# Eight experts: code of ScalarE and VectorE written out per expert, and four buffers for the modulation weights

## The chip, the cores and the metric

The kernel runs on one core of one Trainium2 chip. The metric is the device time of one execution in microseconds (us), lower is better. A core has five engines that run side by side, each with its own instruction stream: TensorE (PE) for matrix products, VectorE (DVE), ScalarE (ACT), GpSimd (POOL) and SyncE (SP), which here only issues transfers (DMAs). They meet at semaphores. Each engine has a sequencer that fetches its code from memory and executes loops, branches and waits.

## The reference, cut to what matters

Two layers of a decoder, 512 tokens of width 1024, float32. Layer 0 ends in a dense SwiGLU, layer 1 in eight experts of which each token takes two.

```python
for layer in range(DEPTH):
    mod = c_act @ w_mod[layer] + b_mod[layer]
    shift1, scale1, gate1, shift2, scale2, gate2 = ...split(mod, 6)
    h = x * (1.0 + scale1) + shift1
    y = _hybrid_mixer(h, w_in[layer], ..., w_o[layer], cos, sin)   # starts with z = h @ w_in, 1024 -> 2470
    x = _layer_norm(ALPHA * x + (1.0 + gate1) * y, ...)
    h = x * (1.0 + scale2) + shift2
    if layer % 2 == 0:
        y = _swiglu(h, ffn_w_gate[j], ffn_w_up[j], ffn_w_down[j])  # hidden width 2816
    else:
        y = _moe_swiglu(h, router_w[j], exp_w_gate[j], exp_w_up[j], exp_w_down[j])
    x = _layer_norm(ALPHA * x + (1.0 + gate2) * y, ...)

def _swiglu(x, wg, wu, wd):
    return (jax.nn.silu(x @ wg) * (x @ wu)) @ wd
# _moe_swiglu: the two largest of x @ w_router choose a token's experts, their softmax weighs them;
# y[token] = sum over its two experts of weight * _swiglu(row, wg[e], wu[e], wd[e]), hidden width 3584
```

How many rows an expert gets depends on the data: the kernel reads the counts while it runs.

## The kernel before, in words

**Products.** A float32 product is made of three products in a rounded format. Weights come in units of 512 KB (128 x 1024 elements) through a ring of RING = 6 buffers: SP loads RAW, ACT rounds it to WH (round_unit, L185), DVE takes the rest, RAW - WH, to WL (rest_unit, L191), and PE multiplies high by high, high by low and low by high. PE gives a unit back through unit_used, DVE hands one over through split, ACT through rounded.

**Modulation.** The rows of w_mod are summed by DVE: mod_sum (L346 to L358) adds CACT[k] times a 128 x 1024 block MODW to MACC, eight blocks for one sum q. POOL loads the blocks (mod_load, L307 to L324) into two buffers, each again once the sum that read it has ended (modw_used). PE reduces MACC over the partitions (mod_reduce, L361 to L371), DVE takes the result (mod_take, L373 to L381). This is done beside w_in, whose five chunks of 512 columns have four units each: in a chunk c that MOD_WHEN names, DVE makes four splits, then the eight sums, then mod_take, and PE reduces at the chunk's end.

**Dense FFN.** swi_pe (loop at L772), swi_act (L806) and swi_dve (L843) have a hardware loop (Fori) each, a pass of which covers 256 columns of the hidden width.

**Experts.** expert (L1261 to L1266) is one Fori over the eight experts on PE, ACT and DVE. At its head the count is read, and by_width (L1244 to L1253) is a tree of If and Else that leads to one of seven bodies, for 128 to 512 rows. The body for 128 rows is narrow_pe, narrow_act (L946) or narrow_dve (L984), again with a Fori inside; the others are wide ones. After it come units_ahead (L1257), which prepares AHEAD = 6 units of the next expert, and the copy of the result y from the PSUM banks: ACT copies the left half to NYT (one block of 128 rows) or YT (more), L1570, DVE the right half, L1775, ACT waits for both and issues the store to expert_rows, L1576. Then comes the jump that closes the If, and the jump back to the loop's head. POOL has a loop of its own that loads the rows of the next expert (XG, L1398 to L1408). block_scale and block_split prepare those rows, transposed, for PE.

In this run the counts lead to bodies of 128, 128, 128, 224, 448, 128, 128 and 128 rows. On the time line w_in of layer 0 stands at 50 to 190 us, the dense FFN at 420 to 804, w_in of layer 1 at 839 to 986, the experts at 1254 to 2803 (the joins between them near 1385, 1525, 1665, 1900, 2400, 2540 and 2680), and the last layer norm to the end.

## Time and profile before

| | |
|---|---|
| median of 3 runs | 2861.69 us (2854.57 to 2865.99) |
| the profiled execution, by the same clock | 2860.84 us |
| its span | 2859.2 us |
| PE busy | 2417.9 us, 85% |
| DVE busy | 1661.1 us, 58% |
| ACT busy | 1218.4 us, 43% |
| POOL busy | 279.7 us, 10% |
| mean DMA rate | 182 GB/s |
| mean granted TensorE clock | 0.918 |

The span is that of the profiled core from its first to its last instruction; the profiled execution's own time is 1.6 us longer. Busy shares are averages over stages with different limits: what holds PE up is seen from its waits, and a clock of 1.00 is 2.4 GHz, 0.50 is 1.2 GHz.

### The profile page before, as it was taken

The numbers are of one execution on the slowest core, as the hardware profiler recorded it, in microseconds if no ns is written. First come the engines' busy times: TensorE is split into PE (matmuls) and PEld (weight loads), VectorE is DVE, ScalarE is ACT, GpSimd is POOL, SyncE is SP. The second block draws the span as 40 slices with busy tenths as digits, with TensorE's granted clock in tenths as the row PEclk, the third lists the DMA queues.
The fourth block names the chain that finished last, engine by engine and source line by source line (L and its number), as shares of the span: only waits on it lengthen the run. The fifth ranks groups of instructions, "written<-read, shape, count | busy, mean of one in ns | idle before, by whom it ended". The sixth has DMA issues, their size and how long they took to land. (4 is left out here: it accounts for less than half of the span.)

```text
span 2859.2 us, 36159 instructions
## 1 busy us (share of the span) xinstructions
PE 2417.9 (85%) x12114; PEld 2054.6 (72%) x12115; DVE 1661.1 (58%) x1864; ACT 1218.4 (43%) x1638; POOL 279.7 (10%) x283
## 2 busy tenths in 40 slices
PE   4878689999968786859898969977999996989892
PEld 4667568777756675648686869976999885868681
DVE  5544656644375446549797945543333334979795
ACT  2234422222131255337686744432222223868682
POOL 1130018500002300010000000000000000000004
PEclk9988889999989898879999989987999997999996
DMA  7646114432126401059898956652333324989893
GB/s 283 217 125 246 43 59 148 154 95 88 59 90 206 121 30 59 30 200 375 300 377 313 370 190 195 195 171 61 100 106 104 102 88 145 373 300 376 293 378 127
DMA packets 231571, 521.34 MB, mean 182 GB/s; under 512 B 18060, under 2 KB 43762, under 8 KB 231408
## 3 DMA queue, kind: packets, MB, share of 16 engines
q1 hardware_dynamic: 211248, 448.47, 45.7%
q0 software_dynamic: 18496, 64.80, 7.1%
q10 hardware_dynamic: 1664, 6.29, 0.6%
q8 instruction: 54, 0.88, 0.1%
q14 instruction: 109, 0.89, 0.1%
HBM read 488.05 MB, written 29.36 MB: 181 GB/s over the span
## 5 line engine op out<-in xcount | busy, mean ns | idle before, releaser
L191 DVE TENSOR_TENSOR WL<-RAW,WH 128x1024 fp32r<-128x1024 f32 (+1 forms) x802 | 993.2, 1262 | 582.2 <-ACT WH L185 552.7
L185 ACT CAST WH<-RAW 128x1024 fp32r<-128x1024 f32 (+1 forms) x802 | 826.3, 1051 | 811.1 <-PE PS L1028 273.8
L873 PE MATMUL PS<-WH,HTH 128*128 128x512 f32 x672 | 272.1, 405 | 61.2 <-DVE WL L191 42.6
L1028 PE MATMUL PS<-HTH,WH 128*128 128x224 f32 (+1 forms) x896 | 290.9, 325 | 14.1 <-DVE HTL L224 6.2
L1028 PE MATMUL PS<-HTH,WL 128*128 128x224 f32 (+1 forms) x896 | 289.7, 323 | 0.0
L1028 PE MATMUL PS<-HTL,WH 128*128 128x224 f32 (+1 forms) x896 | 289.5, 323 | 0.0
L873 PE MATMUL PS<-WH,HTL 128*128 128x512 f32 x672 | 267.3, 398 | 0.0
L873 PE MATMUL PS<-WL,HTH 128*128 128x512 f32 x672 | 267.2, 398 | 0.0
L873 PEld LDWEIGHTS PS<-WH,HTH 128*128 128x128 f32 x672 | 129.7, 193 | 90.4 <-DVE WL L191 46.8
L1028 PEld LDWEIGHTS PS<-HTH,WH 128*128 128x128 f32 x896 | 172.4, 192 | 24.6 <-issue 17.0
L1028 PEld LDWEIGHTS PS<-HTH,WL 128*128 128x128 f32 x896 | 172.5, 193 | 7.5
L1028 PEld LDWEIGHTS PS<-HTL,WH 128*128 128x128 f32 x896 | 172.3, 192 | 7.6
L1832 PE MATMUL PS<-WH,HTH 128*128 128x512 f32 (+1 forms) x320 | 131.7, 411 | 31.3 <-DVE WL L191 26.0
L747 PE MATMUL PS<-HTH,WH 128*128 128x512 f32 x352 | 139.2, 396 | 12.8 <-PE PS L761 6.8
L873 PEld LDWEIGHTS PS<-WH,HTL 128*128 128x128 f32 x672 | 129.5, 193 | 28.3
L873 PEld LDWEIGHTS PS<-WL,HTH 128*128 128x128 f32 x672 | 129.9, 193 | 26.3
L747 PE MATMUL PS<-HTH,WL 128*128 128x512 f32 x352 | 138.2, 393 | 0.0
L747 PE MATMUL PS<-HTL,WH 128*128 128x512 f32 x352 | 138.0, 392 | 0.0
L358 DVE SCALAR_TENSOR_TENSOR MACC<-MODW,CACT,MACC 128x1024 f32<-128x1024 f32 x64 | 82.2, 1284 | 88.4 <-DMA MODW<-in_w_mod 86.6
L1832 PE MATMUL PS<-WL,HTH 128*128 128x512 f32 (+1 forms) x320 | 129.4, 404 | 0.0
L1832 PE MATMUL PS<-WH,HTL 128*128 128x512 f32 (+1 forms) x320 | 128.7, 402 | 0.0
L1398 POOL DMA_DIRECT2D XG<-expert_rows x8 | 4.6, 572 | 1130.6 <-PE PS L243 1124.6
(276 smaller groups left out, 4248.6 us busy)
## 6 DMA issues: line engine op xcount, KB each, us to landing
RAW<-in_exp_w_gate SPq DMA_DIRECT2D x224, 512.0 KB, 5.3
RAW<-in_exp_w_up SPq DMA_DIRECT2D x224, 512.0 KB, 5.2
RAW<-in_exp_w_down SPq DMA_DIRECT2D x224, 512.0 KB, 5.0
MODW<-in_w_mod POOLq DMA_DIRECT2D x80, 512.0 KB, 4.2
RAW<-in_w_in SPq DMA_DIRECT2D x32, 512.0 KB, 5.1
expert_rows<-ZERO SPq DMA_DIRECT2D x4, 4096.0 KB, 28.1
RAW<-in_ffn_w_gate SPq DMA_DIRECT2D x22, 512.0 KB, 3.9
RAW<-in_ffn_w_up SPq DMA_DIRECT2D x22, 512.0 KB, 3.8
```

Source lines behind the costliest of these rows:

```text
L185: eng.copy(WH[s][:, 0:n], RAW[s][:, 0:n]).then_inc(rounded, 1)
L191: eng.tensor_tensor(WL[s][:, 0:n], RAW[s][:, 0:n], WH[s][:, 0:n].bitcast(fp32), SUB).then_inc(split, 1)
L358: eng.scalar_tensor_tensor(out=MACC[q % 2][:, :], in0=rows[:, :], scalar=CACT[:, k:k + 1], in1=MACC[q % 2][:, :], op0=MUL, op1=ADD).then_i ...
L747: ins = eng.matmul(PS[:, 2 * w + fc, :], wt[s][:, o:o + P], xt[:, k, :], start=(k == 0 and j == 0), stop=(k == DC - 1 and j == 2))
L873: ins = eng.matmul(PS[:, w, :], xt[:, k, 0:P], wt[s][:, kk * 512:(kk + 1) * 512], start=(k == 0 and j == 0), stop=(k == DC - 1 and j == 2))
L1028: ins = eng.matmul(o, wt[s][:, f:f + P], xt[:, k, 0:N], start=(k == 0 and j == 0 and (not small or fc % 2 == 0)), stop=(k == DC - 1 and j ...
L1398: pool.dma_start(XG[:, 0:1, :], xv[:, ds(4 * e, 1), :]).then_inc(rows_in, 16)
L1832: ins = pe.matmul(PS[:, c % 2 * 4 + i, 0:n], ht[:, k, i * P:(i + 1) * P], wt[s][:, kk * n:(kk + 1) * n], start=(k == 0 and j == 0), stop=( ...
```

## The change

1. MODW has four buffers: the two in OA, the second row of GB, and TMP (from where the modulated rows of h1 have been split on; the load into it waits for te_l). Where sums run beside other users of these places, two are used. In w_in DVE makes two sums behind each of a chunk's four splits, and no longer eight behind the fourth.
2. The dense FFN's loops on PE, ACT and DVE, and those inside the 128-row bodies on ACT and DVE, are written out (Python's range for Fori).
3. On ACT and DVE each expert has its own code, one after the other, and by expert_forms three bodies instead of seven, for 128, 256 and 512 rows. PE keeps its Fori over the experts and its seven bodies.
4. y in blocks: PE transposes the last block first and block 0 last. ACT and DVE copy the blocks above 0 inside the body, ACT stores them (y_more). Block 0 is copied to Y0 behind the join of the If, once for all forms (y_copy(…, 0, …)). POOL, whose loop is written out, stores Y0 two of its turns later (y_first), behind the loads for expert e + 1 and e + 2.
5. At the end of a 128-row body PE adds two products of zeros of 128 columns, which raise y_t, instead of a bare sem_inc. The last expert leaves out preparing rows for a next one.

The order of instructions on DVE in a chunk of w_in of layer 0, before, from the first split to the second of the eight sums; WL, RAW and WH are ring buffers, MACC_103 the sum, MODW_105 and 106 its blocks:

```order
L191 TENSOR_TENSOR WL_64<-RAW_52,WH_58 128x1024 [waits rounded]
L191 TENSOR_TENSOR WL_65<-RAW_53,WH_59 128x1024 [waits rounded]
L191 TENSOR_TENSOR WL_66<-RAW_54,WH_60 128x1024 [waits rounded]
L191 TENSOR_TENSOR WL_67<-RAW_55,WH_61 128x1024 [waits rounded]
L358 SCALAR_TENSOR_TENSOR MACC_103<-MODW_105,CACT,MACC_103 128x1024 [waits modw_used,modw_ready0,macc_init0]
L358 SCALAR_TENSOR_TENSOR MACC_103<-MODW_106,CACT,MACC_103 128x1024 [waits modw_used,modw_ready1]
```

and the same splits and sums after:

```order
L193 TENSOR_TENSOR WL_64<-RAW_52,WH_58 128x1024 [waits rounded]
L372 SCALAR_TENSOR_TENSOR MACC_103<-MODW_105,CACT,MACC_103 128x1024 [waits modw_used,modw_ready0,macc_init0]
L372 SCALAR_TENSOR_TENSOR MACC_103<-MODW_106,CACT,MACC_103 128x1024 [waits modw_used,modw_ready1]
L193 TENSOR_TENSOR WL_65<-RAW_53,WH_59 128x1024 [waits rounded]
L372 SCALAR_TENSOR_TENSOR MACC_103<-MODW_107,CACT,MACC_103 128x1024 [waits modw_used,modw_ready2]
L372 SCALAR_TENSOR_TENSOR MACC_103<-MODW_108,CACT,MACC_103 128x1024 [waits modw_used,modw_ready3]
L193 TENSOR_TENSOR WL_66<-RAW_54,WH_60 128x1024 [waits rounded]
```

Six of the eight sums now stand between the splits and two behind the fourth; the second, third and fourth split have two, four and six sums ahead of them that stood behind them, and the blocks come from four buffers instead of two.

ACT at the end of a 128-row body before, from the last prepared unit to the jump that closes the If:

```order
L185 CAST WH_61<-RAW_55 128x1024 [waits unit_used]
L1259 UNCONDITIONAL_BRANCH
L1564 REGISTER_ALU
L1569 ISA [waits unit_used]
L1570 COPY NYT<-PS 128x512 [waits y_stored]
L1573 REGISTER_ALU
L1576 ISA [waits y_out,y_out_dve]
L1576 DMA expert_rows<-NYT 128x1024
L1250 UNCONDITIONAL_BRANCH
```

That jump goes 1193 rows forward to the loop's end, from where a jump back over 1310 rows leads to the loop's head, where the count is read and the tree is entered (TMP, the next rows' scaled columns, WH a unit):

```order
L1264 ISA
L1265 TENSOR_LOAD CNT
L1265 ISA x2
L1250 COMPARE_AND_BRANCH
L292 ISA
L182 ISA [waits te_scaled]
L184 ISA [waits raw_ready4]
L185 ACT_TABLE_LOAD
L185 CAST WH_62<-RAW_56 128x1024 [waits unit_used]
```

The same place after, at the end of one expert's 128-row body; the jump goes over the two other bodies, 228 rows:

```order
L187 CAST WH_58<-RAW_52 128x1024 [waits unit_used,raw_ready0]
L187 CAST WH_59<-RAW_53 128x1024 [waits unit_used,raw_ready1]
L187 CAST WH_60<-RAW_54 128x1024 [waits unit_used,raw_ready2]
L187 CAST WH_61<-RAW_55 128x1024 [waits unit_used,raw_ready3]
L1275 UNCONDITIONAL_BRANCH [waits y_out]
```

and where it arrives, behind the end of the 512-row body (the first three rows, of which the 128-row path has none), Y_139 being Y0:

```order
L1307 COPY YT<-PS 128x512 [waits y_more_stored,y_transposed] x3
L1623 DMA expert_rows<-YT 128x3x1024 [waits y_out_dve,y_out]
L1277 UNCONDITIONAL_BRANCH
L1307 COPY Y_139<-PS 128x512 [waits y_first_stored,y_transposed]
L1295 TENSOR_LOAD CNT
L1295 ISA x2
L1275 COMPARE_AND_BRANCH
L187 CAST WH_62<-RAW_56 128x1024 [waits te_scaled,unit_used,raw_ready4]
```

Copy and store have left the place ahead of the jump; the copy alone stands behind it, and from it the code runs on into the next expert's count and first rounding, without a jump back and without a table load. On DVE the copy stands 286 rows behind the jump.

The diff, cut; waits that only change a semaphore's name are left out:

```diff
-        MODW = [at(f"MODW{i}", [P, D], fp32, oa_at + 4096 * (2 + i)) for i in range(2)]
+        MODW = [at(f"MODW{i}", [P, D], fp32, o) for i, o in enumerate((oa_at + 8192, oa_at + 12288, gb_at + 4096, tmp_at))]
...
-        NYT = at("NYT", [P, 1, D], fp32, arena + 22528)
+        Y0 = at("Y0", [P, 1, D], fp32, arena + 22528)
...
+        MODW_AT = {}
+        for m in range(2 * DC, 12 * DC):
+            slot = m % 2 if 6 <= m // DC < 8 else m % 4
+            earlier = [n for n in MODW_AT if MODW_AT[n][0] == slot]
+            MODW_AT[m] = slot, len(earlier) + 1, max(earlier, default=2 * DC - 1)
...
-                eng.wait_ge(modw_used, m - 1)
-                eng.dma_start(MODW[m % 2][:, :], w_mod[l, :, k, s * D:(s + 1) * D]).then_inc(modw_ready[m % 2], 16)
+                slot, _, earlier = MODW_AT[m]
+                eng.wait_ge(modw_used, earlier + 1)
+                if slot == 3:
+                    eng.wait_ge(te_l, TE["h1", l] + 8)
+                eng.dma_start(MODW[slot][:, :], w_mod[l, :, k, s * D:(s + 1) * D]).then_inc(modw_ready[slot], 16)
...
-        def mod_sum(eng, q):
-
-            eng.wait_ge(macc_init[q % 2], 16 * (q // 2 + 1))
-            for k in range(DC):
+        def mod_sum(eng, q, ks=range(DC)):
+
+            if 0 in ks:
+                eng.wait_ge(macc_init[q % 2], 16 * (q // 2 + 1))
+            for k in ks:
                 m = 8 * q + k
                 if q < 2:
                     eng.wait_ge(mod_first[m % RING], 16 * (m // RING + 1))
+                    rows = RAW[m % RING]
                 else:
-                    eng.wait_ge(modw_ready[m % 2], 16 * (m // 2 - 7))
-                rows = RAW[m % RING] if q < 2 else MODW[m % 2]
+                    slot, count, _ = MODW_AT[m]
+                    eng.wait_ge(modw_ready[slot], 16 * count)
+                    rows = MODW[slot]
...
-            with eng.Fori(1, sw.G) as g:
+            for g in range(1, sw.G):
...
-            eng.sem_inc(y_t, 4)
+            for h in range(2):
+                ins = eng.matmul(PS[:, 4 + h, 0:P], ZERO[:, 0:P], ZERO[:, 0:P], start=False, stop=True,
+                                 skip_group_check=True)
+            ins.then_inc(y_t, 4)
...
-            with eng.If(e < NE - 1):
-                for j in range(AHEAD):
-                    part(eng, SWI_BASE[1] + j, EXP_D * (e + 1))
+            for j in range(AHEAD if e < NE - 1 else 0):
+                part(eng, SWI_BASE[1] + j, EXP_D * (e + 1))
...
+        def expert_forms(eng, e, engine_body):
+            count = eng.value_load(CNT[0:1, e:e + 1], min_val=0, max_val=T)
+            sw = Exp(SWI_BASE[1], e)
+            by_width(eng, count, lambda N: engine_body(sw, e, N), [P, 2 * P, T])
+
+        def y_copy(eng, e, sb, h):
+
+            r = TC - 1 - sb
+            eng.wait_ge(y_t, 4 * e + r + 1)
+            if e:
+                eng.wait_ge(y_more if sb else y_first, 16 * e)
+            dst = YT[:, sb - 1, h * 512:(h + 1) * 512] if sb else Y0[:, 0, h * 512:(h + 1) * 512]
+            src = PS[:, 4 + sb % 2 * 2 + h, :]
+            (eng.tensor_copy(dst, src) if h else eng.copy(dst, src)).then_inc(y_outv if h else y_out, 1)
+
+        def y_skip(eng, e, n, done):
+
+            eng.wait_ge(done, 4 * e + 4)
+            eng.sem_inc(done, n)
...
+            for e in range(NE + 2):
+                if e < NE:
+                    count = pool.value_load(CNT[0:1, e:e + 1], min_val=0, max_val=T)
...
+                if e >= 2:
+                    pool.wait_ge(y_out, 4 * (e - 2) + 8)
+                    pool.wait_ge(y_outv, 4 * (e - 2) + 8)
+                    pool.dma_start(xv[:, 4 * (e - 2):4 * (e - 2) + 1, :], Y0[:, :, :]).then_inc(y_first, 16)
...
-                yt = NYT if N == P else YT
-                for sb in range(blocks):
-                    if N == P:
-
-                        act.wait_ge(unit_used, used_at(sw.last(3)))
-                    else:
-                        act.wait_ge(y_t, 4 * e + sb + 1)
-                    if sb == 0:
-
-                        act.wait_ge(y_st, CLEARED + 16 * e)
-                    ins = act.copy(yt[:, sb, 0:512], PS[:, 4 + sb % 2 * 2, :])
-                    ins.then_inc(y_out, 1 if sb < blocks - 1 else 5 - blocks)
-
-                act.wait_ge(sem("y_out_dve"), 4 * e + 8)
-                act.wait_ge(y_out, 4 * e + 8)
+                if N == P:
+                    y_skip(act, e, 3, y_out)
+                    act.sem_inc(y_more, 16)
+                    return
+                if N < T:
+                    y_skip(act, e, 2, y_out)
+                more = range((N - 1) // P, 0, -1)
+                for sb in more:
+                    y_copy(act, e, sb, 0)
+                act.wait_ge(y_out, 4 * e + 7)
+                act.wait_ge(y_outv, 4 * e + 7)
                 yv = ybuf.rearrange("(b p) d -> p b d", p=P)
-                act.dma_start(yv[:, ds(4 * e, blocks), :], yt[:, 0:blocks, :]).then_inc(y_st, 16)
-            expert(act, body)
+                act.dma_start(yv[:, 4 * e + 1:4 * e + 1 + len(more), :], YT[:, 0:len(more), :]).then_inc(y_more, 16)
+
+            for e in range(NE):
+                expert_forms(act, e, body)
+                y_copy(act, e, 0, 0)
...
-                    for q in MOD_WHEN[l, c]:
-                        mod_sum(dv, q)
+                        for q in MOD_WHEN[l, c]:
+                            mod_sum(dv, q, range(2 * u, 2 * u + 2))
...
+                    y_skip(dv, e, 3, y_outv)
+                    return
+                if N < T:
+                    y_skip(dv, e, 2, y_outv)
+                for sb in range((N - 1) // P, 0, -1):
+                    y_copy(dv, e, sb, 1)
+
+            dv.sem_inc(y_outv, 4)
+            for e in range(NE):
+                expert_forms(dv, e, body)
+                y_copy(dv, e, 0, 1)
...
+                for sb in range(blocks - 1, -1, -1):
+                    r = TC - 1 - sb
+                    if N > 2 * P and r >= 2:
+                        pe.wait_ge(y_out, 4 * e + 3 + r)
+                        pe.wait_ge(y_outv, 4 * e + 3 + r)
                     for k in range(DC):
                         ins = pe.transpose(PS[:, 4 + sb % 2 * 2 + k // 4, k % 4 * P:(k % 4 + 1) * P],
                                            ACC[:, k, sb * P:(sb + 1) * P], ident)
-                    ins.then_inc(y_t, 1 if sb < blocks - 1 else 5 - blocks)
+                    ins.then_inc(y_t, 5 - blocks if sb == blocks - 1 else 1)
```

## Rows read from the trace of the kernel before

**Rows 1.** the page's first line

```profile
span 2859.2 us, 36159 instructions
```

**Rows 2.** window, length, PE, PEld, DVE, ACT, POOL, clock, DMA share, GB/s

```profile
2565.00:2660.00 95.00, 95.00 (x428) 77.97 (x427) 88.48 (x81) 75.65 (x79) 0.00 (x0) 1.00 1.01 374
```

**Rows 3.** PE's waits (total, times, longest) and timeline (start, length) at joins

```profile
PE PS L873 <- DVE WL L191: 42.6, 4, 13.2
...
1401.05 0.80 PE L873 MATMUL PS<-WH,HTH 128*128 128x512 f32 x1 [7.31 <-DVE WL L191]
...
PE PS L873 <- PEq L293: 2.0, 1, 2.0
...
2553.54 0.80 PE L873 MATMUL PS<-WH,HTH 128*128 128x512 f32 x1 [10.97 <-DVE WL L191]
```

**Rows 4.** sequencers, L1250 and L1264, 2534 to 2551: ns, first to last start

```profile
L1250 DVEq COMPARE_BRANCH  x2: 47/48/50, 2536.4 to 2548.5; - x2
L1250 ACTq COMPARE_BRANCH  x2: 34/36/38, 2539.7 to 2549.5; - x2
...
L1264 DVEq ALU_OP  x1: 40/40/40, 2540.3 to 2540.3; - x1
...
L1264 ACTq ALU_OP  x1: 35/35/35, 2545.6 to 2545.6; - x1
...
L1264 DVEq FUSED_REGOPS  x1: 62/62/62, 2547.7 to 2547.7; - x1
L1264 ACTq FUSED_REGOPS  x1: 56/56/56, 2548.8 to 2548.8; - x1
```

**Rows 5.** timeline of ACT, 2532 to 2557 us

```profile
2531.29 4.88 ACT L185 CAST WH<-RAW 128x1024 fp32r<-128x1024 f32 x5
...
2549.89 1.28 ACT L185 ACT_TABLE_LOAD   x1 [13.24 <-ACTq L293]
```

**Rows 6.** waits of PE, 50 to 986 us

```profile
PE PS L366 <- DVE MACC L358: 8.3, 2, 6.6
...
PE PS L747 <- PE PS L761: 6.8, 9, 0.8
...
PE PS L370 <- DVE MACC L358: 5.4, 4, 1.6
```

**Rows 7.** costliest groups and DMA issues of the page

```profile
L191 DVE TENSOR_TENSOR WL<-RAW,WH 128x1024 fp32r<-128x1024 f32 (+1 forms) x802 | 993.2, 1262 | 582.2 <-ACT WH L185 552.7
...
L358 DVE SCALAR_TENSOR_TENSOR MACC<-MODW,CACT,MACC 128x1024 f32<-128x1024 f32 x64 | 82.2, 1284 | 88.4 <-DMA MODW<-in_w_mod 86.6
...
MODW<-in_w_mod POOLq DMA_DIRECT2D x80, 512.0 KB, 4.2
```

**Rows 8.** waits of PE at other joins; branches near 1667

```profile
PE PS L229 <- ACT TMP L217: 19.2, 2, 18.9
...
PE PS L1028 <- DVE HTL L224: 3.7, 1, 3.7
...
PE PS L873 <- PEq L293: 13.1, 1, 13.1
...
PE PS L1028 <- DVE ESIL L1152: 4.5, 1, 4.5
...
L1250 DVEq COMPARE_BRANCH  x3: 43/50/56, 1666.8 to 1668.8; - x3
```

**Rows 9.** busy by window behind three waits, and the second of these waits

```profile
2554.00:2559.00 5.00, 5.00 (x13) 3.84 (x13) 3.95 (x4) 4.97 (x7) 0.00 (x0) 0.50 0.80 269
1898.00:1903.00 5.00, 5.00 (x47) 5.00 (x47) 3.45 (x6) 5.00 (x11) 0.00 (x0) 1.00 0.84 293
81.30:84.70 3.40, 3.40 (x10) 2.62 (x9) 3.40 (x3) 0.00 (x0) 0.00 (x0) 0.50 0.93 295
...
1897.17 0.36 PE L1041 MATMUL PS<-EHH,WH 128*128 128x224 f32 x1 [1.47 <-DVE EHL L1156]
```

**Rows 10.** chain of waits, at its end

```profile
2804.51 2.95 DMA expert_rows<-NYT
```

More of the change, by code:

```diff
@@ L293, in no_more @@
                 eng.sem_inc(s, DC)
-        modw_ready = [sem("modw_ready0"), sem("modw_ready1")]
+        modw_ready = [sem(f"modw_ready{i}") for i in range(4)]
+        MODW_AT = {}
[3 more added lines that the diff above has]
+            MODW_AT[m] = slot, len(earlier) + 1, max(earlier, default=2 * DC - 1)
         mod_first = [sem(f"mod_first{i}") for i in range(RING)]
@@ L338, in mod_sum_pool @@
             m = 8 * q + k
[L339 to L340 removed]
+            slot, count, _ = MODW_AT[m]
+            w = MODW[slot][:, :]
+            eng.wait_ge(modw_ready[slot], 16 * count)
             eng.tensor_tensor(w, w, CACT[:, k:k + 1].to_broadcast([P, D]), MUL).then_inc(modw_scaled, 1)
@@ L805, in swi_act @@
             body(1, True)
-            with eng.Fori(2, sw.G) as g:
+            for g in range(2, sw.G):
                 body(g, False)
@@ L842, in swi_dve @@
             body(1, True)
-            with eng.Fori(2, sw.G) as g:
+            for g in range(2, sw.G):
                 body(g, False)
@@ L945, in narrow_act @@
             body(1, True)
-            with eng.Fori(2, sw.G) as g:
+            for g in range(2, sw.G):
                 body(g, False)
@@ L983, in narrow_dve @@
             body(1, True)
-            with eng.Fori(2, sw.G) as g:
+            for g in range(2, sw.G):
                 body(g, False)
@@ L1219, in swi_load @@
             gu(sw.unit0, 0)
-            with eng.Fori(1, sw.G) as g:
+            for g in range(1, sw.G):
                 gu(lambda j: sw.unit(g, j), g)
@@ L1766, in body @@
                 units_ahead(dv, e, rest_unit)
[L1767 to L1779 removed]
+                if N == P:
+                    y_skip(dv, e, 3, y_outv)
[8 more added lines that the diff above has]
+                y_copy(dv, e, 0, 1)
             def ready(i):
```

85 lines of the change are left out of this document (40 added, 45 removed).

## The prediction

> **What bounds the kernel now.** I read the waits of TensorE first, then what its sequencer and those of ScalarE and VectorE do at the places with the long waits, then the DMA share. The core's span is 2859.2 us [rows 1], of which I look for what PE waits. Inside an expert of 128 rows nothing waits: over 95 us of one, PE is busy for all 95, DVE for 88.5, ACT for 75.7, at full clock, and the DMA share is 1.01 [rows 2]. So time is lost between the experts. PE has its first six units of the next expert (units_ahead) and stops at the seventh, for a split of DVE: four times, 42.6 us in all; the first of these waits, 7.31 us, and one of the later ones, 10.97, stand by themselves [rows 3].
>
> The sequencers say why. At the join near 2540 us DVE's takes the jump that closes its If at 2536.4 and stands at the loop's end at 2540.3; it jumps back and reads the loop's head at 2547.7. ACT's jumps at 2539.7 (it first waits for DVE's copy, to issue the store), arrives at 2545.6, and is at the head at 2548.8 [rows 4]. Two long jumps each: 3.9 and 7.4 us on DVE, 5.9 and 3.2 on ACT, 5.1 in the mean. ACT then loads a table, 1.28 us, after 13.24 us of idleness [rows 5], and only then rounds unit seven. (The branches stand on L1250 and L1264; a MOVE or FUSED_REGOPS at a loop's head is its first instruction.)
>
> The Trainium skill (Runtime: NRT & Kernel Launch, Instruction fetch mechanics) says that prefetch is purely sequential and that a taken branch out of the pages at hand waits for a DMA; by that rule the trace agrees that such jumps are what is paid here.
>
> In w_in the end of a chunk is late. PE waits for the sums over MODW before it may reduce them: 8.3 us in two waits and 5.4 in four, 13.7 together [rows 6]; the 64 sums, 1.284 us each, stood 86.6 us for their rows, as two buffers let a load start only when a sum has ended, and POOL's 512 KB lands 4.2 us later [rows 7].
>
> **Four buffers, two sums behind each split: -13.5.** A chunk's eight sums are 8 x 1.284 = 10.3 us of DVE, its splits 4 x 1.26 [rows 7], some 5. With four rows loaded when a chunk begins, split, two sums, split, two sums ends near 8 us; the fifth row, asked for after the first sum (2.5), is there near 7.5, before its turn at 8.6. All sums end near 15 us; PE's 96 products take 96 x 95 / 428 = 21.3 by their rate in rows 2, 23 with the slow start of rows 9. PE needs a new split every 5.9 us and gets one every 3.8. The chunk-end waits go but for 0.05 each. What is late next is mod_take and the first split of the next chunk, which stay behind PE's reduction: nothing is gained there, nor at the fifth chunk, where no sums are. POOL's order of loads is as before; the fourth buffer lies in TMP and is waited for once per layer behind the last h1 split, before PE's chunk begins. Bounds: a gain of all 13.7, or a loss of 10 (third rival).
>
> **Dense FFN without loops: -4.5.** PE loses 6.8 us in nine trips in waits for a product of its own, 0.75 each [rows 6], over ten trips 7.5. The register step, the branch and the computed wait go; the wait for its own last product stays. Bounds 0 and 7.5; I take 0.45 each. ACT and DVE have idle time there, and PE hides what they save.
>
> **Copies behind the join, code per expert.** Now a sequencer makes one jump per join, over two other forms (228 rows of the order on ACT, 286 on DVE) instead of 1193 forward and 1310 back on ACT. It makes it as soon as the last split is handed over, since neither copy nor store stands before it; POOL stores Y0 later, behind loads that it has already issued, and the next copy of Y0 is an expert away. No table load stands at a join. Worked at the join shown: DVE jumps at 2536.4 as now [rows 4], lands 5.1 later at 2541.5, copies, reads the count and has its waits behind it after 1.3 (my estimate from ACT's way from 2548.8 at the head to its table load at 2549.9, and some more for DVE), and splits unit seven in 1.2: 2544.0. PE ends unit six at 2553.54 - 10.97 = 2542.6 [rows 3]. Left: 1.4. ACT is ahead of that: its last rounding starts, and its sequencer is free, at 2535.2 (2531.29 + 4 x 4.88 / 5, rows 5), 5.1 for the jump, 1.1 for count and waits, 1.1 to round: 2542.5.
> - first join: 9.6 of such a wait goes, and this one is 7.3 long since PE's own jump held it for 2.0 just before [rows 3]: -7.3
> - the other three (42.6 - 7.3 = 35.3): each leaves 1.4: -31.1
> - to the expert of 224 rows: PE waits 19.2 for ACT's scaled rows [rows 8]. ACT is spared a long jump (5.1), the table load (1.3) and what it waited for DVE's copy before its own jump (2535.2 to 2539.7 above, some 4): 10.4. DVE is spared the long jump alone, 5.1, and comes last after that. The jump over one form in the tree stays; DVE made it, with another branch, between 1666.8 and 1668.8 [rows 8], 1.9. I take -8, between the two.
> - to the expert of 448 rows: PE's own jumps through its tree stay. Behind them 3.7 us wait for DVE [rows 8], and a shorter wait for ACT stands there too; both now come before PE; the chain of eight scale-and-split pairs remains: -4
> - from 448 rows to 128: 13.1 us at PE's own sequencer [rows 8], unchanged: 0. PE's program is not unrolled there.
>
> Bounds for a jump over two forms: 1.9, the short jump's, and 7.4, the longest; I take 5.1, the mean of the four.
>
> **Clock: -6.7.** After the 11 us wait PE runs its next 5 us at a granted clock of 0.50; after a wait of 1.5 us that ends at 1897 it is 1.00 [rows 9]. These are 1.2 and 2.4 GHz, so such a stretch of 5.5 us costs 2.7. The first join's goes (the 2.0 us stop at PE's own jump stays, with its own stretch); of three others I count half, 4.0.
>
> **What it adds: +3.** ACT and DVE take 256 for 224 and 512 for 448 columns. PE covers that but for the product it waits on, 4.5 us [rows 8]; an eighth to a seventh of it and of one more like it: +1 (0 to 2). Two 128-column products per 128-row expert, at 95 / 428 = 0.22 us for 512 columns [rows 2]: 12 x 0.06 = 0.7. The last Y0 store is POOL's: its 512 KB takes 4.2 us [rows 7] where ACT's took 2.95 on the chain [rows 10]: +1.3. The skill's page (DMA: Bandwidth & Descriptors, Latency and other measured facts) has about 1 us to the first byte on POOL's path against 0.6 on ACT's; that alone would be +0.4.
>
> **Sum.** 13.5 + 4.5 + 7.3 + 31.1 + 8 + 4 + 6.7 = 75.1, less 3.0: -72.1. The profiled execution took 2860.8 us by the clock of the times, 0.9 under the median of 2861.7. 2860.8 - 72.1 = 2788.7, on the median's level 2789.6; I say 2790. Own range of this case: 2779 to 2801.
>
> **Rivals.**
> - *The jump is short enough to be nearly free* (1.9 us or less). For it: the short jump in rows 8, and 228 rows are far fewer than 1193. Against: it crosses twice as many rows as that one. Then three waits of 1.4 go (4.2), the other half of the clock (4.0), 3 at the 224 join: 2779. If the chunk starts in w_in also keep their clock, which now drops to 0.50 for 3.4 us [rows 9] at seven chunk starts, 1.7 each, 12 more: 2767. By the skill's rule of the two pages a jump inside them costs nothing, which is this case.
> - *The long jump stays long and the expert starts behind.* At 7.4 each, 3.7 is left at three joins (+6.9), the half clock stays (+4.0), and the 224 join gives 2.3 less for the long jump and 5.5 less if the one in its tree is long too (+7.8): 2809. For it: DVE's jump of 7.4; DVE at 93% and DMA at its full share [rows 2] leave little to catch up with, whereas the long waits refilled the ring. Against: at those jumps the instruction fetch shared the DMA with weight loads as it will, and three of four took less than 6.
> - *The sums hold up the splits.* If pairs keep today's pace, (86.6 / 8 + 10.3) / 4 = 5.3 us, plus 1.1, DVE gives a split every 6.4 us where PE wants one every 5.9: 0.5 x 3 x 7 chunks lost and the 13.5 not won: 2814. Against: the first four rows are there at the start.
> - *Slower: PE cannot be fed straight code.* If each of ten FFN trips, now at new addresses, costs PE a fetch, at half of the 13.1 us that two jumps made, and a half-clock stretch, 10 x (6.6 + 2.7) = 93, and the 4.5 are not won: 2888. It decides once a trip's code arrives more slowly than its 34 us of use. Against: w_in is straight code and its 96 products of a chunk run without a wait.
>
> **Chances.** Forecast 0.50, cheap jump 0.18, long jump 0.23, sums in the way 0.04, starved PE 0.03, the change not doing what it says 0.02 (about 2861). 2772 to 2814 holds 0.8 and a little more. What a measurement of this kernel can tell from no change is about 0.5%, 14 us: faster 0.95, same 0.02, slower 0.03.
>
> **What would show it.** The four waits of PE for a split at the seventh unit: 0 at the first, 1 to 2 at the others (0: cheap jump; over 3: long jump), and the granted clock behind them. One jump per join on ACT and DVE. No wait of PE for MACC over 0.2 us and few waits of the sums for MODW. FFN trips of 33.6 instead of 34.0 us. PE's 13.1 us as before. I am wrong if a wait appears inside the 128-row experts or at splits inside a w_in chunk, or if any join costs more than 5 us outside PE's own jumps.

## The result, and the profile after

The changed kernel takes 2764.53 us, median of four runs (2764.02 to 2769.38), the kernel before 2861.38 beside it (2854.57 to 2865.99): ratio 0.9667, 95% interval 0.9645 to 0.9689. That is 97 us less where 72 were forecast: 14.5 us under the forecast's own range (2779 to 2801), and 7.5 under the low end of the wide one (2772 to 2814).

The page of the changed kernel, its first line and the line of TensorE:

```profile
span 2763.0 us, 34460 instructions
...
PE 2391.8 (87%) x12126; PEld 2040.2 (74%) x12127; DVE 1671.4 (60%) x1859; ACT 1202.5 (44%) x1614; POOL 283.6 (10%) x290
```

The span is 96.2 us shorter. TensorE's busy time fell from 2417.9 to 2391.8 us, 26.1 less, although it executes twelve products more: the same products ran at a higher granted clock (0.933 in the mean, where it was 0.918). The other 70.1 us are idle time. This split of a gain in two, busy time and idle time, is the first thing to read off two pages, and here it already points at the term that was too small, the clock, for which 6.7 us were forecast.

The waits of TensorE (line, for what, total us, times, longest), 40 to 986 us, in the changed kernel:

```profile
PE PS L1882 <- DVE WL L193: 23.7, 9, 6.0
...
PE PS L763 <- PE PS L777: 2.8, 9, 0.3
```

No wait for MACC is left, where there were 8.3 and 5.4 us [rows 6]; the nine waits of 0.8 in the dense FFN are now 0.3 each. The waits for a first split in w_in stay, as forecast, but for one: at the last chunk of layer 0 5.01 became 2.26.

The timeline of TensorE, in order of time: at the first join (its own stop), at the seventh unit behind the second join, at the expert of 224 rows, and at the seventh unit behind the two last joins (start, length, in brackets the idle time before it):

```profile
1350.17 0.49 PE L889 MATMUL PS<-WH,HTH 128*128 128x512 f32 x1 [2.10 <-PEq L295]
...
1481.30 0.50 PE L889 MATMUL PS<-WH,HTH 128*128 128x512 f32 x1 [1.49 <-DVE WL L193]
...
1607.37 0.82 PE L231 MATMUL PS<-CST,XG 128*128 128x128 f32 x2 [9.82 <-ACT TMP L219]
...
2470.24 0.50 PE L889 MATMUL PS<-WH,HTH 128*128 128x512 f32 x1 [1.15 <-DVE WL L193]
...
2592.60 0.50 PE L889 MATMUL PS<-WH,HTH 128*128 128x512 f32 x1 [0.86 <-DVE WL L193]
```

At the first join only TensorE's own stop of 2.1 stands, and the 7.31 [rows 3] are gone. At the three others 1.49, 1.15 and 0.86 are left of waits of 11 to 13 us. The wait for ScalarE's scaled rows at the expert of 224 rows is 9.8 us, where the longest such wait was 18.9 [rows 8].

The sequencers' branches of the changed kernel at the join near 1475 us (durations in ns, first and last start):

```profile
L1275 ACTq COMPARE_BRANCH  x2: 34/36/38, 1471.7 to 1478.2; - x2
L1275 DVEq COMPARE_BRANCH  x2: 50/52/53, 1473.3 to 1479.6; - x2
```

and VectorE's timeline there:

```profile
1469.73 5.76 DVE L193 TENSOR_TENSOR WL<-RAW,WH 128x1024 fp32r<-128x1024 f32 x5
1478.95 0.69 DVE L1307 COPY Y<-PS 128x512 f32<-128x512 f32 x1 [3.46 <-issue]
1480.02 3.50 DVE L193 TENSOR_TENSOR WL<-RAW,WH 128x1024 fp32r<-128x1024 f32 x3 [0.38 <-DVEq L295]
```

VectorE's sequencer jumps at 1473.3, while its last splits still run, and its copy starts at 1478.95: one jump of 5.6 us where there were two [rows 4]. It splits the next unit 1.1 us after the copy began. Of the 5.6 us only 3.5 are idle time of the engine.

The clock, as windows (length, busy of PE, PEld, DVE, ACT, POOL, then the granted clock, DMA share, GB/s). Before, behind the 13.21 us wait of the second join:

```profile
1537.60:1542.00 4.40, 4.39 (x10) 3.47 (x11) 3.37 (x3) 4.37 (x6) 0.00 (x0) 0.50 0.70 225
```

and in the changed kernel behind the stop of 2.10 and the wait of 1.49, and behind three chunk starts of w_in:

```profile
1350.20:1353.00 2.80, 2.80 (x12) 2.33 (x13) 1.77 (x2) 0.44 (x1) 0.50 (x1) 1.00 0.98 324
...
1481.30:1485.00 3.70, 3.70 (x16) 3.04 (x17) 3.43 (x3) 2.71 (x4) 0.00 (x0) 1.00 1.04 399
...
101.20:104.50 3.30, 3.27 (x11) 2.65 (x12) 3.20 (x3) 1.18 (x2) 0.98 (x2) 0.73 0.68 175
...
843.70:847.00 3.30, 3.26 (x8) 2.65 (x9) 3.20 (x3) 0.09 (x1) 0.96 (x2) 0.53 0.65 173
...
870.00:873.00 3.00, 2.69 (x7) 2.19 (x8) 2.90 (x4) 1.46 (x2) 0.53 (x1) 0.61 0.52 143
```

The full clock holds behind all four joins between two 128-row experts, where the forecast had the half clock stay behind half of the three later ones; in both further profiles of this kernel it holds there too (in one of them some 4 us at half clock come 10 us behind the second join's wait). In w_in the half-clock stretches have become shorter. Behind the four chunk starts of layer 0 the granted clock was 0.64, 0.50, 0.60 and 0.50 before and is now 1.00, 0.73, 1.00 and 0.59; in layer 1 it was 0.63, 0.59, 0.50 and 0.50 and is now 0.53, 0.61, 0.67 and 0.50 (windows of 3 to 4 us).

### The profile page after: what moved, and what is told of

Read it like the earlier page. It is cut to its first block and busy times, and to the rows that moved or that the text cites. A ratio compares the mean times of both kernels' runs of the same rounds, so it can differ in the third digit from the quotient of the medians.

```text
span 2763.0 us, 34460 instructions
## 1 busy us (share of the span) xinstructions
PE 2391.8 (87%) x12126; PEld 2040.2 (74%) x12127; DVE 1671.4 (60%) x1859; ACT 1202.5 (44%) x1614; POOL 283.6 (10%) x290
## 5 line engine op out<-in xcount | busy, mean ns | idle before, releaser
L1049 PE MATMUL PS<-HTH,WH 128*128 128x224 f32 (+1 forms) x896 | 290.7, 324 | 14.5 <-DVE HTL L226 6.3
L1049 PEld LDWEIGHTS PS<-HTH,WH 128*128 128x128 f32 x896 | 172.4, 192 | 24.7 <-issue 17.4
L889 PEld LDWEIGHTS PS<-WH,HTH 128*128 128x128 f32 x672 | 127.3, 189 | 46.2 <-issue 13.6
L763 PE MATMUL PS<-HTH,WL 128*128 128x512 f32 x352 | 138.1, 392 | 0.0
L908 PE MATMUL PS<-WH,NHH 128*128 128x512 f32 x336 | 106.2, 397 | 4.1 <-DVE NHL L983 4.1
```

Of the source, the lines that this page charges most:

```text
L763: ins = eng.matmul(PS[:, 2 * w + fc, :], wt[s][:, o:o + P], xt[:, k, :], start=(k == 0 and j == 0), stop=(k == DC - 1 and j == 2))
L889: ins = eng.matmul(PS[:, w, :], xt[:, k, 0:P], wt[s][:, kk * 512:(kk + 1) * 512], start=(k == 0 and j == 0), stop=(k == DC - 1 and j == 2))
L908: ins = eng.matmul(PS[:, 4 + h, :], ht[:, fc, :], wt[c % RING][:, h * 512:(h + 1) * 512], start=False, stop=False, skip_group_check=True)
L1049: ins = eng.matmul(o, wt[s][:, f:f + P], xt[:, k, 0:N], start=(k == 0 and j == 0 and (not small or fc % 2 == 0)), stop=(k == DC - 1 and j ...
```

## The experiments

Ratios are against runs of the kernel before on the same chip, whose medians lay between 2853 and 2861 us; so medians of different experiments compare to some 4 us, and smaller differences are read from stages of the profile. A stage is the time between two landmarks of TensorE's timeline; the stages are given as length / busy time of TensorE, in us.

### Part 1 alone, and part 1 with the dense FFN

The edit of mod_only: the kernel before with MODW_AT and the split of mod_sum from the diff above, and

```diff
-                    for q in MOD_WHEN[l, c]:
-                        mod_sum(dv, q)
+                        for q in MOD_WHEN[l, c]:
+                            mod_sum(dv, q, range(2 * u, 2 * u + 2))
```

> The kernel before with part 1 alone (four MODW buffers, two sums behind each split in w_in). Theory A (a wait that goes takes the half-clock stretch behind it along, and in w_in this is as large as the waits): w_in of both layers shrinks by 13 us each as in the changed kernel, so 26 us less than before, and 31 us if the 5.5 us that TensorE's busy time lost in the first attention of layer 0 hang on part 1 too. Theory B (the forecast's sum: only the 13.7 us of waits for MACC go, the clock at the chunk starts stays): 13 to 15 us less, and the clock behind the chunk starts as before (0.50 to 0.64).

2828.79 us, ratio 0.9912 (0.9890 to 0.9933): 25 us less, and 28 by the medians. w_in of layer 0 went from 147.97 / 125.86 to 139.08 / 124.37, of layer 1 from 154.79 / 127.64 to 138.13 / 120.66. Theory B falls: part 1 is worth about twice the waits for MACC. But theory A's halves are not there either. The layers shrank by 8.9 and 16.7 us, not by 13 each, and of the 25.5 together 17.1 are idle time and 8.5 busy time, so the clock gives about half of what the waits give.

mod_ffn adds on TensorE (and on ScalarE and VectorE likewise, from 2 on)

```diff
-            with eng.Fori(1, sw.G) as g:
+            for g in range(1, sw.G):
```

> Part 1 and the dense FFN without loops, the experts as before. Both theories: 4 us less than part 1 alone (trips of 33.54 us instead of 34.01, eight to nine of them). What then is missing to the changed kernel is the experts' part: theory A expects 62 to 63 us, the forecast 54 to 56.

2823.85 us, 0.9887 (0.9869 to 0.9906), 5 us less by the medians, as both expected (the intervals overlap; the stage with the dense FFN is 6.9 us shorter). From here to the changed kernel 59 us are missing by the medians (63 by the ratios), which is the experts' part.

### Is it the buffers or the place of the sums?

sums_behind is the changed kernel with the lines shown for mod_only taken back, so that the eight sums stand behind the fourth split again. two_buffers is the changed kernel with

```diff
-            slot = m % 2 if 6 <= m // DC < 8 else m % 4
+            slot = m % 2
```

> The changed kernel with the eight sums behind the fourth split again, but with four buffers. Theory A (the buffers carry the gain: four splits end near 7 us, eight sums of 1.28 us with half of their rows there end near 18 to 20 us, ahead of TensorE's 23): within 2 us of the changed kernel. Rival (the place of the sums carries it): the waits for MACC come back, 10 us or more slower than the changed kernel.

2765.38 us (2763.54 to 2768.98), 0.9682: no difference that can be told, the same stages to 0.1 us in w_in (135.05 and 141.70).

> The changed kernel with two MODW buffers, the sums still two behind each split. Theory A (four buffers carry the gain of part 1): the sums go at the pace of the loads, 86.6 us of waiting for 64 of them before, and now hold up the splits behind them: TensorE waits for splits inside a chunk or at its end, 13 to 30 us slower than the changed kernel. Rival (the place of the sums is enough, since they start earlier in the chunk): within 5 us of the changed kernel.

2776.63 us, 0.9717 (0.9688 to 0.9746), 12 us more. TensorE's timeline in w_in of layer 1:

```profile
849.70 3.78 PE L380 MATMUL PS<-MACC,CST 128*128 128x512 f32 x4 [6.44 <-DVE MACC L372]
...
855.93 0.50 PE L1882 MATMUL PS<-WH,HTH 128*128 128x512 f32 x1 [2.45 <-DVE WL L193]
...
874.69 0.50 PE L1882 MATMUL PS<-WH,HTH 128*128 128x512 f32 x1 [0.52 <-DVE WL L193]
```

One long wait for MACC is back, 6.44 us in the first chunk of layer 1; no other of them is, although they made about half of the 13.7 us. Two waits for a split stand inside a chunk, 0.52 here and 0.70 in layer 0. TensorE's idle time in w_in shows the same: in layer 0 it was 22.1 us before, 15.4 with two buffers and 14.7 in the changed kernel, in layer 1 27.1, 24.7 and 17.5. So four buffers bring the whole gain wherever the sums stand, and two sums behind each split bring nothing on top of them, but about half of the gain without them (12 us lost of the 25 of part 1). The 12 us, 14 by the ratios, stand at the low end of the 13 to 30 that theory A expected.

### What at the joins was the gain?

expert_loop is the changed kernel with one loop over the experts on ScalarE and VectorE (and what a loop needs: counts and addresses by register, the If in units_ahead, y_first and y_more 16 higher). ScalarE has the same edit:

```diff
-            for e in range(NE):
+            with dv.Fori(0, NE) as e:
                 expert_forms(dv, e, body)
                 y_copy(dv, e, 0, 1)
```

> The changed kernel with ScalarE's and VectorE's experts back in one hardware loop: three bodies, inner code without loops and the copy behind the join stay, what comes back is the jump to the loop's head. Theory A (the second far jump at each join was the gain): VectorE reaches the head 6 to 8 us later, TensorE's wait at the seventh unit is 6 to 9 us where it is 0 to 1.5, with a half-clock stretch of 2.7 us behind it: 25 to 40 us slower than the changed kernel. Rival (the jump back lands on code that was fetched before and costs 0.2 us, as TensorE's does between 128-row experts): within 3 us of the changed kernel.

2805.03 us, 0.9821 (0.9799 to 0.9843): 40 us more than the changed kernel by the medians, 44 by the ratios. The stages from the first expert on are 36 us longer. TensorE's waits in it for a split at the seventh unit:

```profile
PE PS L889 <- DVE WL L193: 25.9, 4, 8.3
```

the sequencer of VectorE at the loop's end and head:

```profile
L1829 DVEq COMPARE_BRANCH  x1: 56/56/56, 1495.1 to 1495.1; - x1
L1829 DVEq FUSED_REGOPS  x1: 63/63/63, 1501.4 to 1501.4; - x1
```

and VectorE's timeline there:

```profile
1495.02 0.69 DVE L1306 COPY Y<-PS 128x512 f32<-128x512 f32 x1 [3.67 <-issue]
1502.72 3.50 DVE L193 TENSOR_TENSOR WL<-RAW,WH 128x1024 fp32r<-128x1024 f32 x3 [7.01 <-DVEq L295]
```

The jump back leaves at 1495.1 and is at the head at 1501.4, 6.3 us, although the head's code had been run twice by then; at the last join, behind seven passes, it is still 5.7 us. The second far jump, with the half clock behind it, is thus some two thirds of the experts' gain (40 of 59 us). The rest, 19 us, stands between mod_ffn and expert_loop, where TensorE's waits for a split at the seventh unit fall from 43.5 to 25.9 us. The table load, the wait for the store ahead of ScalarE's jump, three bodies for seven and the half clock behind the waits can all have a part in it; these were not parted, and which of them matters is not shown.

copy_ahead puts y_copy of block 0 back into the body, ahead of the jump:

```diff
                     y_skip(dv, e, 3, y_outv)
+                    y_copy(dv, e, 0, 1)
                     return
...
             for e in range(NE):
                 expert_forms(dv, e, body)
-                y_copy(dv, e, 0, 1)
```

> The changed kernel with the copy of block 0 of y ahead of the jump, at the end of each body, and not behind the join. Theory A (what was gained at the joins is the second long jump, the table load and ACT's wait for the store, not the place of the copy): DVE's jump starts at most 1 us later, 0 to 4 us slower in all than the changed kernel. Rival (the early start of the jump is what pays): the jump waits for TensorE's last product of the expert, 4 us or more at each of four joins, 15 us or more slower with half-clock stretches behind them.

2766.8 us (2761.66 to 2772.87), 0.9694: no difference that can be told. In its profile one of the two last joins is 2 us longer, the others are as in the changed kernel.

seven_forms gives expert_forms all seven widths:

```diff
-            by_width(eng, count, lambda N: engine_body(sw, e, N), [P, 2 * P, T])
+            by_width(eng, count, lambda N: engine_body(sw, e, N), WIDTHS)
```

> The changed kernel with seven bodies per expert on ScalarE and VectorE in place of three; the jump at a join goes over six bodies and not two. Theory A (a jump out of the fetched code costs the same however far it goes, 5.5 and 5.9 us at the join at 1475 us): joins between 128-row experts within 1 us each of the changed kernel; the exact widths give back 1 to 2 us in the expert of 448 rows, but the tree costs a jump or two more there and at 224 rows, beside TensorE's own jumps: within 5 us of the changed kernel in all. Rival (the cost grows with the rows jumped over): waits of 4 us or more at three joins, 10 to 25 us slower.

2766.79 us (2761.5 to 2770.33), 0.9686: the same, the joins within 0.8 us. The jumps of ScalarE and VectorE at these four joins take 3.8 to 5.7 us over six bodies and 3.9 to 5.9 over two, so the price does not grow with the code that is jumped over.

inner_loops puts Fori back inside the 128-row bodies of both engines:

```diff
-            for g in range(2, sw.G):
+            with eng.Fori(2, sw.G) as g:
```

> The changed kernel with the loops inside the 128-row bodies on ScalarE and VectorE put back. Theory A (both engines have slack in those bodies, and a jump of a loop that short is cheap): within 2 us of the changed kernel. Rival (each pass costs a fetch): VectorE, 89 to 93% busy there, falls behind, 10 us or more slower.

2766.76 us (2761.53 to 2769.3), 0.9685: the same in all, although in its profile the wait at the seventh unit behind the second join is 5.2 us and that stage 3 us longer than in the changed kernel's first profile.

### TensorE's own jumps

pe_tree changes TensorE's tree alone:

```diff
+        def by_width_pe(eng, count, body):
+            with eng.If(count <= P):
+                body(P)
+            with eng.Else():
+                with eng.If(count > 384):
+                    by_width(eng, count, body, [448, 512], 1)
+                with eng.Else():
+                    by_width(eng, count, body, [224, 256, 320, 384], 2)
```

> The changed kernel with TensorE's tree of bodies in another order: behind the body for 128 rows the question is whether the count is over 384, then 448 or 512, else the others. For the expert of 448 rows TensorE takes one far jump in the tree where it took three (3.99, 4.77 and 4.81 us in the trace of the changed kernel). Theory A (each far jump is paid where TensorE's own sequencer is last): 7 to 9.5 us less. The expert of 224 rows takes one jump more, beside a wait of 9.8 us for ScalarE's rows: 0. Rival (ScalarE or VectorE is hardly earlier, so that the wait changes its name): 0 to 4 us less.

2760.86 us (2757.67 to 2763.03), 0.9658. TensorE's branches before the expert of 448 rows in the changed kernel:

```profile
L1275 PEldq COMPARE_BRANCH  x5: 81/3988/4809, 1847.2 to 1872.2; - x5
```

and in pe_tree, two lines of the tree:

```profile
L1282 PEldq COMPARE_BRANCH  x1: 4221/4221/4221, 1860.8 to 1860.8; - x1
...
L1275 PEldq COMPARE_BRANCH  x2: 72/1752/3431, 1849.7 to 1865.2; - x2
```

The first product behind them, in the timelines of the changed kernel and of pe_tree:

```profile
1872.49 5.32 PE L231 MATMUL PS<-CST,XG 128*128 128x128 f32 x24 [21.88 <-issue]
```

```profile
1865.57 1.97 PE L231 MATMUL PS<-CST,XG 128*128 128x128 f32 x8 [12.37 <-issue]
```

```profile
L1289 PEldq COMPARE_BRANCH  x1: 208/208/208, 1467.9 to 1467.9; - x1
...
L1289 PEldq COMPARE_BRANCH  x1: 6093/6093/6093, 1850.6 to 1850.6; - x1
```

The same instruction costs 0.2 us behind an expert of 128 rows and 6.1 behind the expert of 224 rows, whose body is another and larger one; that the size of this code makes the difference is argued, not shown. In pe_tree TensorE's stop went from 21.9 to 12.4 us, two jumps. The stage is only 6.2 us shorter, since some 3 us of that come back as waits behind the stop, 1.36 of them for ScalarE's scaled rows. The 2 us that the next stage lost (166.8 for 164.5) are within what profiles of the changed kernel itself differ by (166.5 and 167.0 in two more, below). By the medians it is 4 us less, inside what the intervals allow for nothing.

pe_unrolled writes TensorE's experts out on top of that:

```diff
-            with eng.Fori(0, NE) as e:
-                count = eng.value_load(CNT[0:1, ds(e, 1)], min_val=0, max_val=T)
+            for e in range(NE):
+                count = eng.value_load(CNT[0:1, e:e + 1], min_val=0, max_val=T)
```

> The kernel pe_tree with TensorE's experts written out one after the other as well. Theory A (a jump to code of which nothing was fetched before costs TensorE 4 to 6 us, of which its queue hides 2 to 3; a jump to a place it was at lately costs 0.2): the jumps back behind the experts of 224 and 448 rows go (6.1 and 5.3 us), but at four joins between 128-row experts a far jump appears, 2.1 us of TensorE each as at the first join, three of them new: 2 to 6 us less than pe_tree. Rival (written-out code gives each join a short way, as on ScalarE): 10 us less. Other rival (the code of each trip is fetched late): slower.

2759.98 us (2754.65 to 2765.82), 0.9674 (0.9651 to 0.9697): no gain over pe_tree that can be told. Its trace has a branch of 3.4 to 4.6 us behind each expert of 128 rows, where the loop has one of 4.4 at the first join and 0.2 at the three later ones between 128-row experts; and no jump back of 5 to 6 us at two others. Theory A's two halves are there and cancel: the stage to and with 224 rows is 3.3 us longer than in pe_tree, the one from 448 to 128 rows 4.6 shorter. The 2 to 6 us less that it expected did not come.

### The clock by itself

fill adds to the changed kernel products of zeros while TensorE waits for the first split of a chunk:

```diff
+                        if u == 0 and c:
+                            if c >= 2:
+                                pe.wait_ge(z_out, 20 * l + 4 * (c - 2) + 1)
+                            for f in range([0, 9, 5, 5, 20 if l else 9][c]):
+                                pe.matmul(PS[:, c % 2 * 4, :], ZERO[:, 0:P], ZERO[:, :], start=True, stop=True,
+                                          skip_group_check=True)
                         pe.wait_ge(split, b + 4 * c + u + 1)
```

> The changed kernel in which TensorE runs products of zeros (5 to 20 of 512 columns) at the start of the second to fifth chunk of w_in, while it waits for the first split; they add nothing to the result. Theory A (the half clock follows from the engine's idleness): the granted clock behind these starts becomes 1.00 instead of 0.53 to 0.77, the first attention of layer 0 keeps or betters its clock, 6 to 12 us less than the changed kernel. Rival (the half clock comes from something else at a chunk's start, as the reduction products of one column): no change of the clock, and 0 to 2 us more.

2758.87 us (2755.63 to 2760.16), 0.9651 (0.9622 to 0.9681). The windows behind the same three chunk starts as above, and behind the fifth chunk's of layer 1, which stood at 0.50:

```profile
100.60:104.00 3.40, 3.29 (x15) 2.41 (x16) 3.06 (x4) 2.75 (x6) 0.37 (x1) 1.00 0.21 25
...
842.90:846.20 3.30, 3.30 (x15) 2.75 (x16) 3.20 (x3) 0.01 (x1) 1.05 (x2) 1.00 0.66 169
...
868.00:871.00 3.00, 3.00 (x13) 2.51 (x14) 2.90 (x3) 1.12 (x2) 0.74 (x2) 1.00 0.61 176
...
924.00:927.50 3.50, 3.50 (x20) 3.43 (x19) 3.50 (x4) 0.00 (x0) 3.48 (x6) 1.00 0.92 219
```

The granted clock is 1.00 at each of them. The reduction products still stand at the chunk starts, so the rival falls: the half clock there came from TensorE's idleness, and products that compute nothing bring the full clock back. What this is worth in time is less sure. w_in takes 133.41 and 136.36 us for 135.04 and 141.71, but w_in of layer 1 also took 138.1 to 138.3 in other profiles with the same code there (mod_only, seven_forms). In the whole it is 6 us less by the medians, and the intervals of the two kernels overlap.

fill_tree joins fill and pe_tree, and adds eight such products before w_in.

> fill and pe_tree together, and eight products of zeros more while TensorE waits for the split rows before w_in. Theory A: the two gains add up, 8 to 13 us less than the changed kernel, and the clock at the start of w_in rises earlier. Rival (the eight products run at half clock and hold the first chunk up): no better than pe_tree alone.

2751.17 us (2746.59 to 2755.35), 0.9631 (0.9609 to 0.9653). All its runs are under all runs of the changed kernel, by 13 us in the median; but the kernel before ran 8 us lower beside it too, and by the ratios it is 10 us, with intervals that just overlap. It is likely the fastest of these kernels; these runs do not settle it.

### The same kernels again

> The kernel before, unchanged, a second profile. Theory A (the half-clock stretches behind the waits of 7 to 13 us at four joins and behind the waits for MACC belong to the kernel, the first attention's long course too): TensorE busy 2415 to 2420 us, first attention of layer 0 146.6 us, TensorE's own stop behind the expert of 448 rows 13 us. Theory B (a good part of the 26 us is the course of one profile): busy time 2405 to 2413 us, the first attention at 142 us in this or the next profile.

> The kernel before, a third profile, as the second. Theory A: the same stages within 0.5 us, busy time within 3 us. Theory B: another course in w_in or the first attention.

> The changed kernel, unchanged, a second profile. Theory A: TensorE busy 2389 to 2396 us. Theory B: 2396 us or more, w_in of layer 0 at 138 to 139 us in place of 135, or the first attention at 146.6.

> The changed kernel, a third profile, as the second. Theory A: busy 2389 to 2396 us and the stages of the joins between experts within 0.7 us of the first profile. Theory B: the stages of w_in and the first attention move by 3 to 5 us between profiles of the same kernel.

2861.04, 2863.79, 2774.64 and 2766.53 us. TensorE's line in the second page of before and of the changed kernel:

```profile
PE 2413.9 (84%) x12114; PEld 2052.6 (72%) x12115; DVE 1659.5 (58%) x1864; ACT 1218.6 (43%) x1638; POOL 278.8 (10%) x283
```

```profile
PE 2401.7 (87%) x12126; PEld 2047.3 (74%) x12127; DVE 1673.2 (60%) x1859; ACT 1202.5 (43%) x1614; POOL 283.9 (10%) x290
```

| stage of TensorE | before, three profiles | changed, three profiles | difference of means |
|---|---|---|---|
| w_in, layer 0 | 147.97, 151.12, 147.91 | 135.04, 139.19, 134.96 | -12.6 |
| first attention to output, layer 0 | 146.61, 142.02, 142.01 | 141.64, 146.47, 141.63 | -0.3 |
| output projection and dense FFN | 494.54, 495.13, 493.68 | 490.70, 490.36, 490.67 | -3.9 |
| w_in, layer 1 | 154.79, 154.83, 155.81 | 141.71, 141.64, 141.72 | -13.5 |
| with the first join | 134.55, 134.93, 134.85 | 123.53, 123.00, 123.89 | -11.3 |
| second join | 136.56, 136.70, 136.73 | 125.49, 127.27, 125.40 | -10.6 |
| to and with 224 rows | 249.41, 249.40, 249.22 | 241.50, 241.53, 241.60 | -7.8 |
| to and with 448 rows | 462.58, 464.72, 463.43 | 457.80, 457.54, 458.05 | -5.8 |
| from 448 to 128 rows | 169.63, 168.12, 169.22 | 164.46, 166.48, 166.99 | -3.0 |
| two last joins | 269.05, 268.81, 269.15 | 245.88, 244.77, 246.13 | -23.4 |
| all other stages together | | | -1.3 |
| busy time, whole span | 2417.9, 2413.9, 2418.3 | 2391.8, 2401.7, 2395.8 | -20.3 |
| span | 2859.2, 2859.4, 2862.1 | 2763.0, 2772.8, 2764.7 | -93.4 |

Both theories had a part: the stops and waits at the joins belong to the kernels, but not all the busy time does. The first attention has two courses, 142 and 146.5 us, in either kernel: the 5.5 us of busy time that it showed in the first pair of profiles were chance. The joins repeat to 1 us but for one of 1.8. So some 20 of the 26 us of busy time belong to the change.

## Why the prediction was wrong, point by point

It gave the direction and most of the steps, and missed the size by 25 us of 97, or 21 of 93 between the means of three profiles.

- **The step that failed: the term "Clock: -6.7".** Measured are -20.3 us of busy time, -21 with the 0.7 us of added products taken out. The term counted one stretch at the first join and half of three others. In fact all four joins kept the full clock right behind them, and their busy time fell by 7.9 us. Above all it gave w_in nothing, though it had seen 0.50 behind the chunk starts [rows 9], and there the busy time fell by 8.8 us: the waits for MACC stood right ahead of the waits for a split, and with them gone the clock fell for a shorter time. A further 1.9 came in the expert of 448 rows. The forecast had w_in's clock as an extra inside a rival ("12 more") and not in its sum. Of the 21 us that are missing, this term has 13.6; 3.8 are idle time of w_in and 3.0 the stop behind the expert of 448 rows, both below, and what else was missed nearly cancels.
- **Four buffers: -13.5** as waits: all 13.7 us went. Missed: "nothing is gained there, nor at the fifth chunk"; the first split of layer 0's fifth chunk came 2.75 us earlier, and a wait of 0.6 for ScalarE went. With the clock, w_in is 26 us shorter. The sums among the splits, on which the working was built, were not needed once there were four buffers (sums_behind). Two figures of that working do not follow from its rows, and neither enters the forecast: the fifth row is there near 6.7 (2.5 + 4.2), not 7.5, and 23 us for four splits are 5.75 each, not 5.9.
- **Dense FFN: -4.5**: measured -3.9, trips of 33.54 us, waits of 0.30 for 0.75. Nine trips have this wait, not ten.
- **Copies behind the join, code per expert.** One far jump per join, where 5.1 us was taken: 3.9 to 5.9 us for the eight jumps of ScalarE and VectorE at the four joins, 4.8 in the mean. Waits of 1.49, 1.15 and 0.86 were left where 1.4 was worked out. This mechanism and its sizes were right. Not right was that the early start of the jump, with the copy no longer ahead of it, would count: copy_ahead loses nothing that can be told.
- **224 rows: -8**, measured -7.8. TensorE's wait for ScalarE's rows is 9.1 us shorter; that the gain lies between what ScalarE and what VectorE is spared was a choice, and no run tests it. **448 rows: -4**, measured -5.8, of which idle -3.9.
- **448 to 128: "0", measured -3.0.** TensorE's own stop is 13.1, 12.6 and 13.2 us in the three profiles of before and 9.4, 9.5 and 9.6 in those of the changed kernel; 12.3 and 12.7 in mod_only and mod_ffn, 9.7 to 10.4 in expert_loop, copy_ahead, inner_loops and others. It comes with the experts' part, but not with the missing loop of ScalarE and VectorE. The difference stands in one instruction, the jump back of TensorE's loop, here before and in the changed kernel:

```profile
L1264 PEldq COMPARE_BRANCH  x1: 7992/7992/7992, 2401.4 to 2401.4; - x1
```

```profile
L1289 PEldq COMPARE_BRANCH  x1: 5227/5227/5227, 2330.7 to 2330.7; - x1
```

  It takes 8.0 to 8.8 us in all five profiles with the experts as before, and 5.0 to 6.0 in those with the new ones, expert_loop too. ScalarE and VectorE jump back within 2 us of it before, but in expert_loop within 3 us as well; why it is shorter stays open.
- **What it adds: +3.** The end is 1.0 us longer for 1.3 forecast; the product that TensorE waits on in the expert of 448 rows waits 4.81 for 4.5 us. Some 2 in all.
- **The rivals.** "The jump is nearly free" came near the measured time (2767 with all of the clock), but by luck: its reason is not so, the jump costs 3.9 to 5.9 us. "The long jump stays long" did not occur, nor did the sums hold up a split, nor was TensorE's straight code late. The range was too narrow downwards, since the clock was tied to a rival about jumps where it should have been an unknown of its own.

The Trainium skill (Runtime: NRT & Kernel Launch, Instruction fetch mechanics) says that a taken branch whose target lies outside the two pages at hand forces a DMA fetch before the engine can go on. As to the far jumps the trace agrees: 3.9 to 5.9 us for each of ScalarE and VectorE at the joins between 128-row experts. TensorE's 0.2 us between those experts would fit a target inside the pages at hand, but no row shows which pages were there.

## What to carry to other kernels

Price a wait at its length and the half-clock stretch behind it, and where several waits follow each other, look at what the clock does if one of them goes; compare TensorE's busy time of two profiles before anything else. A branch between big bodies cost its engine 4 to 6 us each time here, and a loop over big bodies two of them per pass: write the outer loop out on engines that must be early again, leave it on an engine that hides it. Take a second profile of an unchanged kernel before explaining 5 us in one stage.

## What the runs showed of the hardware

Stages with identical code took two lengths in profiles of one kernel, 142.0 and 146.6 us for the first attention and 135.0 and 139.2 for w_in, the difference being the busy time of TensorE at a lower granted clock. Products of zeros in idle time raised the granted clock behind it from between 0.50 and 0.73 to 1.00. And a jump back to code that had run before still cost VectorE 5.6 to 6.3 us between 128-row experts, while the like jump of TensorE cost 0.2 there (and 5 to 6 behind the larger experts).
